# Triangular inverses of the gated delta rule: 26-token blocks by substitution on VectorE in the projection stage, in place of doubling steps on TensorE in the recurrence

### Which function is being tuned?

```python
def gdn_chunked(q, k, v, beta, g, S0):          # per chunk of 104 tokens in the kernel
    G = cumsum(g); dec = exp(G_i - G_j) for j <= i
    kb = k * beta
    A  = I + strictly_lower((kb @ k.T) * dec)   # unit lower triangular, one per head and chunk
    rhs = [v * beta, kb * exp(G)]
    U, Wk = triangular_solve(A, rhs)
    qk = (q @ k.T) * dec; qg = q * exp(G); kd = k * exp(g_last - G)
    # the scan over chunks
    w = U - Wk @ S
    o = qg @ S + qk @ w
    S = exp(g_last) * S + kd.T @ w
```

### What does the change do?

The diagonal blocks become 26 tokens wide (4 to a chunk, 40 in all, 4 heads). Keys by keys for all chunks is computed during projection blocks 3 to 5 of the last twelve, and stored in DRAM; the diagonal blocks are read back with 80 pairs of block and head on the partitions, two heads in the free dimension. VectorE inverts them all at once by substitution: 24 steps of a multiply and an add. The inverses go to DRAM and come back per chunk as the block-diagonal R3. With 4 blocks in a chunk the off-diagonal step needs only powers 1 and 2, so one product level goes. In the recurrence this step, the tables and the decayed inputs are made a chunk ahead; operations take four heads at once where two were taken; the PSUM banks are dealt anew. The rows are turned into columns during blocks 5 to 7 of the last twelve.

```diff
+BS = 26
 # projection stage
+                def keys_by_keys(c):
+                    ...
+                    for head in range(HA):
+                        kc = qkv[1][:, head, c * CH:(c + 1) * CH]
+                        mm = pe.matmul(ps_g[0:CH, c % 2, head * CH:(head + 1) * CH], kc, kc, start=True, stop=True)
+                for b in range(2, 3 * NC):
+                    ...
+                    for n in range(NT):
+                        mm = exact_product(pe, ps[:, h, n, 0:TW], ...)
+                        turn = NT * b + n - 11
+                        for c in (2 * turn, 2 * turn + 1):
+                            if 0 <= c < NCH:
+                                keys_by_keys(c)
+                            elif NCH <= c <= 2 * NCH:
+                                turn_rows(c - NCH)
+                def start_inverses():
+                    dve.wait_ge(consts, 80 + 96)
+                    dve.tensor_tensor(W, k_row.to_broadcast(list(W.shape)), b_row.to_broadcast(list(W.shape)), ALU.subtract)
+                    for j in range(BS):
+                        ins = dve.memset(W[:, :, j, 0:j + 1], NEG)
+                    dve.wait_ge(cols_done, 2 * NCH + 2)      # ScalarE: W = exp(W)
+                    dve.scalar_tensor_tensor(W, blocks, -1.0, W, ALU.mult, ALU.mult)
+                def extend_inverses(steps):
+                    for j in steps:
+                        dve.tensor_tensor(part, W[:, :, 0:j, j:j + 1].to_broadcast(shape),
+                                          W[:, :, j:j + 1, j + 1:].to_broadcast(shape), ALU.mult).then_inc(inv, 1)
+                        dve.wait_ge(inv, 2 * j + 3)
+                        dve.tensor_tensor(W[:, :, 0:j, j + 1:], W[:, :, 0:j, j + 1:], part, ALU.add).then_inc(inv, 1)
+                    if b == 7:
+                        start_inverses()
+                    if b in (8, 9, 10):
+                        extend_inverses({8: range(1, 11), 9: range(11, 18), 10: range(18, BS - 1)}[b])
 # recurrence, order of each engine's steps in a chunk; ("y", 1) is y of the next chunk
-REC_PE = ["kk", "k", "qk", "m2_0", "m2t0", "m2_1", "m2t1", "xt", "m4_0", "m4t0", "r1_0", "m4_1", "m4t1", "r1_1", "btcb",
-          "m8_0", "r2_0", "m8_1", "r2_1", "ks", "r3_0", "r3_1", "y0", "yt0", "y1", "yt1", "sy_state", "sy", "sds",
-          "y2_0", "y2t0", "y2_1", "y2t1", "ds_rhs", "y4_0", "z1_0", "y4_1", "z1_1", "z2_0", "z2_1",
-          "w0", "w1", "v", "o0", "ds0", "o1", "ds1"]
+REC_PE = ["ks", "qk", "z1", "btcb", "ds_rhs", ("y", 1), ("yt", 1), "sy_state", "w0", "w1", ("v", 1), ("k", 1),
+          "o0", "ds0", "o1", "ds1", ("y2", 1), "sy", "sds", ("xt", 1)]
+REC_DVE = ["rhs", ("lm", 1), "z1", "qkt", "xdd", "cbt", ("yt", 1), ("vv", 1), "sy_state", "w0", "w1", ("kg", 1), ("qg", 1),
+           "s0", "s1", "sy", "ss", "sy_sum", ("xdt", 1)]
+REC_ACT = ["bt", "rhs", ("y", 1), ("eb", 1), ("egs", 1), ("d_exp", 2), ("vb", 1), ("kd", 1), "o0", "o1", ("y2", 1),
+           ("s_exp", 1)]
+REC_POOL = [("q", 2), ("d", 2), ("qm", 2), ("dm", 2), ("s", 1), ("sm", 1)]
+                wait(v, c - 1, "sy")
+                products(ks_ps, kg, S).then_inc(p.sem, 1)
+                ...
+                wait(v, c, "qkt")
+                if c + 1 < NCH:
+                    off_diagonal_steps(c + 1)     # y = R3 L and its transpose, 8 products
```

More of the change, by code:

```diff
@@ L50 @@
 TAIL = TP - 2 * TW
+BS = 26
+NBC = CH // BS
+NB_T = NCH * NBC
+KK_BLOCK = BS * CH + BS
 def samples(ap, base, stride, lo, hi):
@@ L359, in _ @@
                 across.load_gs(sp, g_dram, 0)
+                sp.wait_ge(inv, INVERTED)
+                for hh in range(HA // 2):
+                    for h_lo in range(2):
+                        sp.dma_start(dinv_dram[:, 2 * hh + h_lo], W[h_lo * NB_T:(h_lo + 1) * NB_T, hh]).then_inc(gates.out, 16)
                 sp.wait_ge(kept, 32)
+                sp.wait_ge(gates.out, 80 + 16 * HA)
             @block.tensor
@@ L975, in copy @@
                 act.copy(dst, src).then_inc(a.sem, 1)
-            def take(name, dst, bank_of, c, g):
-                wait(p, c, f"{name}{g}")
-                copy(dst[:, pair(g), :], sq_(bank[bank_of[g]]))
             def exp(dst):
@@ L1011, in _ @@
                 act.activation(cols.root[:], cols.root[:], ACT.Exp, scale=-0.5).then_inc(cols_exp, 1)
+            gdn_exp(0)
+            eb_exp(0)
             act.wait_ge(cols_exp, 6)
-            gdn_exp(0)
+            values_and_keys(0)
+            act.wait_ge(const_loaded, 32)
+            act.activation(last[:], last[:], ACT.Exp).then_inc(cols_exp, 1)
+            wait(p, 0, "y")
+            copy(y[:], y_ps)
             ssd_exp(0)
+            wait(p, 0, "y2")
+            copy(y2[:], y2_ps)
@@ L1016, in _ @@
+            gdn_exp(1)
             for c in range(NCH):
-                col = columns.of(c)
-                wait(p, c, "v")
-                wait(v, c - 1, "rhs")
-                scaled(vb, wide(V, HA), col["root"])
-                wait(p, c, "k")
-                scaled(kd, wide(K, HA), col["kd"])
-                take("m2_", m2, (Y[0], X[1]), c, 0)
-                take("m2_", m2, (Y[0], X[1]), c, 1)
-                eb_exp(c)
-                for g in range(2):
-                    take("m4_", m4, Y, c, g)
@@ L1028, in _ @@
                 wait(p, c, "btcb")
                 copy(bt[:], bt_ps)
-                for g in range(2):
-                    take("m8_", m8, Y, c, g)
-                for g in range(2):
-                    take("y", y, Z, c, g)
+                wait(p, c, "ds_rhs")
+                copy(drhs[:], drhs_ps)
                 if c + 1 < NCH:
-                    gdn_exp(c + 1)
-                else:
-                    copy(spare[:, 0:1], eps[:])
-                    copy(spare[:, 1:2], eps[:])
@@ L1039, in _ @@
-                for g in range(2):
-                    take("y2_", y2, Y, c, g)
-                    take("y2t", y2t, Z, c, g)
-                wait(p, c, "ds_rhs")
-                copy(drhs[:], wide(KK, HA))
-                for g in range(2):
-                    take("y4_", y4, Y, c, g)
+                    wait(p, c + 1, "y")
+                    copy(y[:], y_ps)
+                    eb_exp(c + 1)
+                if c + 2 < NCH:
+                    gdn_exp(c + 2)
                 if c + 1 < NCH:
-                    ssd_exp(c + 1)
-                else:
-                    copy(spare[:, 2:3], eps[:])
+                    values_and_keys(c + 1)
@@ L1050, in _ @@
                 for g in range(2):
                     wait(p, c, f"o{g}")
-                    copy(tokens(queries[:, pair(g)], c), tall(bank[X[g]]))
+                    copy(tokens(queries[:, pair(g)], c), o_ps[g])
+                if c + 1 < NCH:
+                    wait(p, c + 1, "y2")
+                    copy(y2[:], y2_ps)
+                    ssd_exp(c + 1)
         @block.vector
@@ new lines, in _ @@
+            off_diagonal(0)
+            decayed_inputs(0)
+            transposed_step(0)
+            x_by_dt(0)
+            dve.wait_ge(dve_set, 7)
+            for c in range(NCH):
+                wait(p, c, "ks")
+                wait(a, c, "vb")
+                tt_(rhs[:], vb[:], ks_ps, ALU.subtract)
+                if c + 1 < NCH:
+                    off_diagonal(c + 1)
+                wait(p, c, "z1")
+                tt_(z1[:], z1_ps, vv[:], ALU.add)
+                tt_(qkt[:], qk_ps, dec[:, c % 2, 0:HA], ALU.mult)
+                tt_(xdd[:], xt_ps, bc(columns.of(c)["xd"], PB), ALU.mult)
@@ L1126, in _ @@
                 ins.then_inc(v.sem, 1)
-                wait(p, c, "ks")
-                wait(a, c, "vb")
-                tt_(rhs[:], vb[:], wide(K, HA), ALU.subtract)
-                for g in range(2):
-                    take("yt", yt, X, g)
-                    tt_(vv[:, pair(g), :], sq_(bank[X[g]]), over(ident, HP), ALU.add)
-                tt_(qg[:], tokens(queries, c), eb[:, R_Q:R_K], ALU.mult)
+                if c + 1 < NCH:
+                    transposed_step(c + 1)
                 wait(p, c, "sy_state")
                 wait(a, c, "egs")
-                tt_(yst[:], ys_ps, egs[:], ALU.mult)
+                tt_(yst[:], ys_ps, egs[:, c % 2], ALU.mult)
+                for g in range(2):
+                    wait(p, c, f"w{g}")
+                    dve.tensor_copy(w[:, pair(g), :], w_ps[g]).then_inc(v.sem, 1)
+                if c + 1 < NCH:
+                    decayed_inputs(c + 1)
+                dve.wait_ge(decayed, 2 * c + 1)
+                for g in range(2):
+                    wait(p, c, f"ds{g}")
+                    tt_(S[:, pair(g), :], ds_ps[g], S1[:, pair(g), :], ALU.add)
                 wait(p, c, "sy")
                 if c == 0:
-                    dve.wait_ge(const_loaded, 16)
+                    dve.wait_ge(const_loaded, 32)
                     dve.wait_ge(near_loaded, 32)
                 if c == 1:
-                    dve.wait_ge(x_loaded, 16)
+                    dve.wait_ge(x_loaded, 32)
                 for n in range(4):
```

(94 more changed lines are left out.)

551 lines of the change are left out of this document (281 added, 270 removed).

### Where does the old version spend its time?

How to read it: one execution, slowest core, us unless ns; L and a number is a source line. 1 busy time by engine, 2 the same in 40 slices (tenths; PEclk the granted TensorE clock), 3 DMA queues, 4 the chain that set the end, 5 groups by cost and what they waited for, 6 DMA issues and landing times. The chain is left out here.

```text
span 1463.4 us, 22288 instructions
## 1 busy us (share of the span) xinstructions
PE 1332.7 (91%) x8165; PEld 1193.5 (82%) x8165; DVE 948.1 (65%) x1328; ACT 638.1 (44%) x960; POOL 301.3 (21%) x320
## 2 busy tenths in 40 slices
PE   7999999999999988999999959999937999999990
PEld 5999999999999978998998727888736888888870
DVE  4579766622245345868676767556278999999973
ACT  6331211122220023444443353333216888888874
POOL 0111111100000003646461101000003333333320
PEclk9999999999999998999999759999958999999995
DMA  5010112232111136363441764343155999998938
GB/s 218 29 44 29 58 58 89 90 113 86 64 59 58 47 84 188 71 126 75 99 79 50 267 204 151 122 130 90 56 190 178 269 271 266 268 267 271 283 58 290
DMA packets 118684, 199.21 MB, mean 136 GB/s; under 512 B 64412, under 2 KB 89244, under 8 KB 113732
## 3 DMA queue, kind: packets, MB, share of 16 engines
q1 hardware_dynamic: 103028, 140.70, 31.2%
q0 software_dynamic: 15568, 57.37, 14.1%
HBM read 202.12 MB, written 49.41 MB: 172 GB/s over the span
## 5 line engine op out<-in xcount | busy, mean ns | idle before, releaser
L98 PE MATMUL c_ps<-hn_lo,c_whi 128*128 128x368 f32 x936 | 177.5, 332 | 0.0
L98 PE MATMUL c_ps<-hn_hi,c_wlo 128*128 128x368 f32 x936 | 176.7, 331 | 0.0
L98 PE MATMUL c_ps<-hn_hi,c_whi 128*128 128x368 f32 x936 | 176.7, 331 | 0.0
L2359 DVE TENSOR_TENSOR e_winlo<-e_win,e_winhi 128x2048 fp32r<-128x2048 f32 x66 | 151.2, 2292 | 21.2 <-ACT e_winhi L2287 19.2
L98 PEld LDWEIGHTS c_ps<-hn_lo,c_whi 128*128 128x128 f32 x936 | 159.4, 188 | 4.8 <-issue 4.8
L98 PEld LDWEIGHTS c_ps<-hn_hi,c_wlo 128*128 128x128 f32 x936 | 159.9, 188 | 0.0
L98 PEld LDWEIGHTS c_ps<-hn_hi,c_whi 128*128 128x128 f32 x936 | 159.9, 188 | 0.0
L82 ACT CAST c_whi<-near 128x1024 fp32r<-128x1024 f32 x40 | 41.9, 1047 | 216.5 <-PE c_ps L98 216.5
L2287 ACT CAST e_winhi<-e_win 128x2048 fp32r (+1 forms) x66 | 122.7, 1914 | 3.8 <-DMA e_win<-in_w_gate_up 2.6
L2200 POOL DMA_INDIRECT x_rows<-e_ys,idx_out x33 | 81.7, 2476 | 146.7 <-ACT e_ys L2312 146.7
L603 DVE SCALAR_TENSOR_TENSOR c_y<-c_raw,c_taps,c_y 128x1128 f32<-128x1128 f32 x60 | 83.7, 1394 | 7.0 <-DVE c_y L599 2.1
(11 more groups left out here) (508 smaller groups left out, 2686.9 us busy)
## 6 DMA issues: line engine op xcount, KB each, us to landing
e_win<-in_w_gate_up SPq DMA_DIRECT2D x33, 2048.0 KB
e_wdn<-in_w_down SPq DMA_DIRECT2D x33, 1024.0 KB
near<-in_w_in SPq DMA_DIRECT2D x40, 512.0 KB, 3.5
rc_eb<-g_rows SPq DMA_DIRECT2D x10, 1040.0 KB, 5.9
o_land<-in_w_out SPq DMA_DIRECT2D x8, 768.0 KB, 6.6
x_rows<-o_land POOLq DMA_DIRECT2D x12, 512.0 KB, 4.9
near<-g_rows SPq DMA_DIRECT2D x10, 507.0 KB
kv<-in_xT SPq DMA_DIRECT2D x4, 1104.0 KB, 9.7
```

The lines of the kernel that those rows point to most:

```text
L98: mm = pe.matmul(dst, left(x, k), right(z, k), start=(n == 0 and k == 0), stop=(n == 2 and k == ks - 1))
L2359: dve.tensor_tensor(win_r[1][:, r % 2, ks, :], landed(win, here)[:, ks, :], win_r[0][:, r % 2, ks, :].bitcast(F32), ALU.subtract).then_inc ...
```

### How long did it take before?

| | before |
|---|---|
| median of 3 runs | 1466.95 us (1462.25 to 1473.39) |
| profiled execution, span | 1463.4 us |
| PE busy | 1332.7 us, 91% |
| DVE busy | 948.1 us, 65% |
| ACT busy | 638.1 us, 44% |
| POOL busy | 301.3 us, 21% |

### Did it help?

Change in run time: -5.1%.

| | before | after |
|---|---|---|
| median | 1466.14 us | 1392.18 us (1389.54 to 1396.3, 4 runs) |
| ratio | | 0.9493, 95% interval 0.9471 to 0.9516 |
| profiled span | 1463.4 us | 1390.7 us |
| first operation of the recurrence | 540.3 us | 550.8 us |
| first operation of the sampled stage (end of the recurrence) | 806.1 us | 731.5 us |

(The median of before is over the four runs beside those of the kernel after.) The forecast was 1407 us with a range from 1386 to 1430. The gain of 72.7 us in the profiled spans is made of 10.5 us more ahead of the recurrence, 85.1 us less in it, and 1.9 us more behind it.

The account below looks back on a forecast made before the run. The prediction took TensorE to bound the recurrence before the change, with TensorE and VectorE nearly level after it. Saving 75 us in ten chunks, less 4 and 12 us, gave 59 us less: 1407 us, range 1386 to 1430.

Parts of the forecast that it names:

- TensorE sets the pace of the recurrence: Recurrence before the change: TensorE busy 48.99 us of 50, 230 records and 25 us a chunk.
- 134 records, about 14 us; VectorE 13.5 to 14.5 us; the two take turns, 17.5 us a chunk: Recurrence chunk after the change: both engines nearly level, waiting on each other; 16 us in queue order, about 17.5 with signals.
- Ten chunks save 75 us: Whole recurrence: ten chunks, from 25 us to about 17.5 us each, save 75 us.
- 4 us for a heavier first chunk: Start of the recurrence: the first chunk waits for both transposed steps and the loads of the inverses, 4 us more.
- 12 us in the projection, the substitution free: Projection: keys by keys 8.4 us more, row turning about 4 us; the substitution fits into VectorE's idle time.
- The sum: Whole kernel: 75 us saved, less 4 for the first chunk and 12 for the projection, is 59 us less.
- The rival: Substitution frees the projection's banks and weights some 30 us late, chunks stay near 23 us: 1483 us; slower given 0.02.

### Why was the prediction right?

The direction, the range and the place of the gain were right: the kernel takes 1392 us, 1407 was forecast, and the gain arises in the recurrence. **The main cause of the measured outcome is that the change did two things of which neither alone shows: it took 42% of TensorE's records out of a chunk (96 of 230), and it took the loads, GpSimd's tables and the wait for the state decay out of the chain from one chunk to the next, by making and loading them up to two chunks ahead.** With 88 of the 230 records left out of the kernel before and its order kept, the time was 1458.0 us, 10 us less than before; with the table loads issued earlier alone and all products kept, 1463.0 us, 5 us less; with the products left out and loads, decay and exponentials put in a better order, 1406.8 us. And the kernel after with the single load of the decay rows put back to one chunk deep took 1436.6 us, 44 us more, with the lighter TensorE queue still in place; some of that may be the granted clock, which fell from 0.97 to 0.83 with the waits.

- "TensorE sets the pace of the recurrence": right in the busy time (48.99 of 50 us), but not in what followed from it. Beside TensorE stood a loop without a matmul: about 3 us to issue broadcast loads, 7 us until the tables' load can be used, 13 us of tables and state decay on GpSimd, whose end releases the next issue. Over eight turns it took 24.5 us each, the same as the distance of the chunks behind the first; with the products left out it still took 24.1 us, and with the table loads taken out of it and all products kept the chunks were 23.9 us apart with TensorE busy 98%. So the two were level. The trace of before showed the loop only as GpSimd waiting up to 13.6 us at a time for the load of its tables, and the load queue waiting 126.6 us in 150 for GpSimd. The prediction has no term for it. That its number held all the same is in part luck: the change that it priced happened to move these loads too, and the prediction gives no reason why that should be needed. The 88 records left out alone are 9 us of TensorE's work a chunk at 0.102 us each (an estimate); in the old order the trace gives them 0.6 us. The Trainium skill, on the page Perfetto Trace Analysis, section Identifying the Most-Contended Engine, says to optimize first the engine with the highest occupancy, and warns that TensorE's matmul busy time isn't a measure of its headroom. The trace agrees with the warning: at 98% busy, TensorE's busy time did not tell what taking work from it would win.
- "134 records, about 14 us; VectorE 13.5 to 14.5 us; the two take turns, 17.5 us a chunk": this is the term that was mis-sized most. In the chunks behind the first TensorE was busy 14.3 us and VectorE 12.6, below its range, and the distance was 15.5 us (16.4 with the first). The turns were there but cheaper than allowed for. With VectorE's decayed inputs moved behind the state additions, a chunk took 1.3 us less and the kernel 1382.9 us.
- "Ten chunks save 75 us": the nine distances gave 81.6 us and the last chunk, which makes nothing ahead, 11.7 us more, 93 us in all.
- "4 us for a heavier first chunk": it was 8.2 us (21.3 us from the start of the stage to the first keys-by-queries product in place of 13.1), with DMA at 0.86 of its time and the granted clock at 0.67 from 550 to 590 us. How much of this comes from the loads and how much from the clock was not tried.
- "12 us in the projection, the substitution free": the recurrence starts 10.5 us later. The trace has 8.4 us for keys by keys and 4.6 for the row turns, and both kernels need 7.8 to 7.9 us from the last projection matmul to the next stage. Without the substitution's 48 operations the time was 1389.7 us, the same within the measurement.
- The sum: 93.3 - 8.2 - 10.5 - 1.9 (behind the recurrence) = 72.7 us, against 75 - 4 - 12 = 59. The chunks gained 18 us more than was forecast, which outweighs a first chunk that was priced 4 us too low.
- The rival, a slower kernel because the substitution frees banks and weights 30 us late and chunks stay near 23 us, did not come: neither happened. Its 1483 us doesn't follow from its own terms either; 1467 + 30 + 4 - 20 is 1481, and 1493 with the work added to the projection.
- The forecast gave the off-diagonal step (the products of the inverse's off-diagonal part, made a chunk ahead) no term of its own. Put back to the end of its chunk it cost 16 us (1408.4 us).

Not tried: to what the 3.0 us a chunk between the best kernel with the products left out (19.4 us a chunk) and the kernel after (16.4 us) belong, to the step ahead, to four heads in one operation, or to the banks. The late step made a chunk 2.3 us longer in its trace, which suggests that most of it is the step.

### What carries over to other kernels?

A busy share of 98% says that an engine is full, not that the rest of the kernel could go faster without it. Before pricing work that is taken from it, look for loops that don't pass through it: follow a load from its landing to the use, to the release of its buffer, to the next issue, and add the durations; that sum is the floor under the distance from chunk to chunk, whatever is taken from the full engine. If it lies near the present distance (24 to 24.5 us a turn under 24.5 us a chunk here), the work and the loop have to be cut together, and each alone will look worthless. Leave the first chunk out of the mean: here it was 32.9 us and hid how level the two were.

When work is to be taken from a full engine, the cheap experiment is to leave the work out in the old order: its trace shows the next limit at once.

### What did the runs show of the hardware?

- A VectorE operation with both inputs in SBUF and an operation of GpSimd hold each other up, and the one that starts later waits. Timeline of the kernel after, GpSimd and then VectorE:

```profile
632.30 1.58 POOL L1062 TENSOR_TENSOR rc_decs<-near,col_a 104x832 f32<-104x832 f32 x1
633.96 2.18 POOL L1064 TENSOR_TENSOR rc_decs<-rc_decs,masks 104x832 f32<-104x832 f32 x1
...
642.04 1.34 POOL L1078 TENSOR_TENSOR rc_ss<-rc_ss,rc_last 128x512 f32<-128x512 f32 x1 [3.65 <-DVE rc_ss L1169]
```

```profile
577.49 0.58 DVE L1169 TENSOR_TENSOR rc_kg<-kv,rc_eb 128x416 f32<-128x416 f32 x1
...
633.34 1.00 DVE L1169 TENSOR_TENSOR rc_kg<-kv,rc_eb 128x416 f32<-128x416 f32 x1
634.26 2.33 DVE L1169 TENSOR_TENSOR rc_qg<-q,rc_eb 128x416 f32<-128x416 f32 x1
...
641.87 0.58 DVE L1169 TENSOR_TENSOR x<-x,rc_yst 128x416 f32<-128x416 f32 x1
```

At 577.49, with GpSimd idle, the operation takes 0.58 us. From 633.34 on two of them start behind an operation of GpSimd; those end at 633.88 and 636.14 and VectorE's two at 634.34 and 636.59, 0.46 and 0.45 us later, and so it is in every chunk from 601 to 697 us. So each waited for the end of GpSimd's operation and then ran. At 641.87 VectorE starts first, 0.17 us ahead, and keeps its 0.58 us; there GpSimd's operation takes 1.34 us, where its like for the other state, on 128x512 elements too and with VectorE's operation out of the way, takes 1.05. The Trainium skill, page SBUF — State Buffer, section Who interferes with whom, says that a VectorE instruction with two SBUF inputs and a GpSimd instruction that reads SBUF contend for a shared port and that the later one is blocked whole; this trace agrees. The forecast had priced these operations by their means of before (1.24 and 1.54 us), which belong to the old neighbours.
- A broadcast load cost the issuing queue itself 2.61 us for the two strided halves of the decay rows in one turn of the kernel with the products left out, and 0.57 us for the tables; the tables were used 7.0 us after their issue. With chunks of 16 us, loading the decay rows one chunk ahead and not two cost 44 us.
- The 48 substitution operations on 80 partitions with 48 to 312 elements ran at 0.20 to 0.48 us each, and TensorE stayed busy 40.00 of 40 us above them.
